# Asking for four of six spare weight places one half unit sooner, and using all six again in the last block's closing stage

## The edit

Half units 134 to 137 are asked for when 126 has been used, instead of 127; 138 and 139 are asked for as before. So that the first four lie in the part of `h` that is free by then (rows 0 to 3 of the eight), the spares are taken in turns from `h_hi` and `h_lo`. In the last block half units 146 to 151 go to the spares too, each when the one 12 before it has been used; 152 to 155 then go to the ring slots of 140 to 143, when those have been used.

```diff
     in_spares = [SPARE_AT + 6 + j for j in range(SPARES)]
+    in_last = [SPARE_AT + 18 + j for j in range(SPARES)]
...
             if i in in_spares:
                 where, opens = SLOTS + in_spares.index(i), True
+            elif b == NB - 1 and i in in_last:
+                where, opens = SLOTS + in_last.index(i), False
             elif i in in_keys:
...
-        spares = [t[:, 2 * j:2 * j + 2, :].rearrange("p a t -> p (a t)") for t in (h_hi, h_lo) for j in range(SPARES // 2)]
+        spares = [t[:, 2 * j:2 * j + 2, :].rearrange("p a t -> p (a t)") for j in range(SPARES // 2) for t in (h_hi, h_lo)]
...
-                    if i in (KEY_AT, SPARE_AT):
+                    if i in (KEY_AT, SPARE_AT - 1, SPARE_AT):
                         sp.wait_ge(s_half, HALVES + n)
-                        opening = first_key[2 * (b - 1):2 * b] if i == KEY_AT else first_spare[SPARES * (b - 1):SPARES * b]
+                        whole = SPARES * (b - 1)
+                        opening = {KEY_AT: first_key[2 * (b - 1):2 * b], SPARE_AT - 1: first_spare[whole:whole + 4],
+                                   SPARE_AT: first_spare[whole + 4:whole + SPARES]}[i]
                         for first in opening:
                             load_half(first)
```

## What the kernel has to compute

```python
def even_layer(x, norm_g, w_in, conv_w, pool_w, pool_scale, w_out):
    h = rmsnorm(x, norm_g)
    xa, bg, cg, gate_a, u, gate_b = split_cols(h @ w_in, EVEN_SIZES)
    ya = short_conv_mixer(xa, bg, cg, conv_w) * jax.nn.silu(gate_a)
    yb = pool_mixer(u, pool_w, pool_scale) * jax.nn.silu(gate_b)
    return x + jnp.concatenate([ya, yb], axis=-1) @ w_out

def odd_layer(x, norm_g, w_in, i_bias, f_bias, sinks, w_out):
    h = rmsnorm(x, norm_g)
    (cq, ck, cv, gate_c, dq, dk, dv, di, df, do, gate_d) = split_cols(h @ w_in, ODD_SIZES)
    yc = sliding_window_attention(cq, ck, cv, sinks) * jax.nn.silu(gate_c)
    yd = mlstm(dq, dk, dv, di + i_bias, df + f_bias) * jax.nn.sigmoid(do) * jax.nn.silu(gate_d)
    return x + jnp.concatenate([yc, yd], axis=-1) @ w_out
# the trunk: even_layer, odd_layer, final rmsnorm
```

## Where the time went without the edit

| | us |
|---|---|
| median of 3 runs (lowest to highest) | 1649.6 (1648.49 to 1652.66) |
| the profiled execution's own time | 1651.35 |
| its span in the trace | 1649.5 |
| TensorE matmuls busy | 1621.0 (98%) |
| VectorE busy | 973.3 (59%) |
| ScalarE busy | 492.3 (30%) |
| GpSimd busy | 507.7 (31%) |
| HBM traffic over the span | 245 GB/s |

### Its profile

One profiled execution on the slowest core, in us unless ns is written; L12 is line 12 of the kernel. 1 busy time (PEld: TensorE's weight loads), 2 busy tenths in 40 slices (PEclk: granted clock), 3 DMA queues, 4 the chain that ended last, 5 costly groups with the idle time before them and its releaser, 6 DMA issues.

```text
span 1649.5 us, 20925 instructions
## 1 busy us (share of the span) xinstructions
PE 1621.0 (98%) x7776; PEld 1348.7 (82%) x7776; DVE 973.3 (59%) x1623; ACT 492.3 (30%) x1205; POOL 507.7 (31%) x582
## 2 busy tenths in 40 slices
PE   8999999999999999999999999999999999999997
PEld 7888888778888888887788888888888888888886
DVE  2747336896534773689662276277774237446866
ACT  2001234452300133445330022345441012244632
POOL 9777675447536412343340001000043000100001
PEclk9999999999999999999999999999999999999999
DMA  8988688657888887775896567654498668754457
GB/s 272 341 290 271 223 299 249 212 169 258 298 311 300 314 316 239 254 254 181 318 346 200 194 233 285 201 170 141 142 372 301 192 192 295 254 185 146 133 189 291
DMA packets 184469, 405.47 MB, mean 246 GB/s; under 512 B 34704, under 2 KB 86416, under 8 KB 184368
## 3 DMA queue, kind: packets, MB, share of 16 engines
q1 hardware_dynamic: 162256, 378.85, 66.4%
q10 hardware_dynamic: 22112, 25.28, 5.0%
HBM read 309.64 MB, written 94.44 MB: 245 GB/s over the span
## 4 chain that ended last, share of the span: by engine, by line
PE 84%; DVE 9%; DMA 4%; ACT 1%; issue 1%; POOL 1%; SPq 0%; ACTq 0%; DVEq 0%; POOLq 0%
PE bank L785 12%; PE bank L787 12%; PE bank L786 12%; PE pair_a L785 5%; PE pair_a L787 5%; PE pair_a L786 5%; PE pair_b L785 4%; PE pair_c L785 4%; PE pair_c L787 4%; PE pair_c L786 4%; PE pair_b L787 4%; PE pair_b L786 4%; DMA h_lo<-split_weights 1%; PE pair_a L1169 1%; DMA slot<-split_weights 1%
## 5 line engine op out<-in xcount | busy, mean ns | idle before, releaser
L785 PE MATMUL bank<-h_hi,slot 128*128 128x512 f32 (+1 forms) x976 | 379.7, 389 | 5.5 <-DVE proj L2144 3.3
L787 PE MATMUL bank<-h_hi,slot 128*128 128x512 f32 (+1 forms) x976 | 378.3, 388 | 0.0
L786 PE MATMUL bank<-h_lo,slot 128*128 128x512 f32 (+1 forms) x976 | 377.9, 387 | 0.0
L785 PEld LDWEIGHTS bank<-h_hi,slot 128*128 128x128 f32 x976 | 184.3, 189 | 44.0 <-DVE proj L2144 5.5
L787 PEld LDWEIGHTS bank<-h_hi,slot 128*128 128x128 f32 x976 | 184.2, 189 | 37.9
L786 PEld LDWEIGHTS bank<-h_lo,slot 128*128 128x128 f32 x976 | 184.4, 189 | 36.1
L651 POOL TENSOR_TENSOR slot<-stages,slot 128x512 fp32r<-128x512 f32 x132 | 183.8, 1392 | 11.0
L622 POOL TENSOR_TENSOR rs<-sums,small 128x1 f32<-128x1 f32 x48 | 15.9, 332 | 537.9 <-ACT proj L1328 323.9
L649 POOL TENSOR_SCALAR slot<-stages 128x512 fp32r<-128x512 f32 x132 | 93.5, 708 | 107.6 <-issue 105.0
L786 PE MATMUL pair_a<-h_lo,slot 128*128 128x512 f32 x256 | 99.7, 389 | 0.0
L787 PE MATMUL pair_a<-h_hi,slot 128*128 128x512 f32 x256 | 99.6, 389 | 0.0
(11 more groups left out here) (460 smaller groups left out, 3555.7 us busy)
## 6 DMA issues: line engine op xcount, KB each, us to landing
slot<-split_weights SPq DMA_DIRECT2D x356, 512.0 KB, 4.3
split_weights<-slot SPq DMA_DIRECT2D x132, 512.0 KB, 4.3
slot<-combined_weights SPq DMA_DIRECT2D x76, 512.0 KB, 5.2
stages<-in_even_w_in SPq DMA_DIRECT2D x48, 256.0 KB, 3.9
stages<-in_odd_w_in SPq DMA_DIRECT2D x36, 256.0 KB, 3.8
stages<-in_even_w_out SPq DMA_DIRECT2D x32, 256.0 KB, 4.1
combined_weights<-keys SPq DMA_DIRECT2D x16, 512.0 KB, 4.1
combined_weights<-stages SPq DMA_DIRECT2D x32, 256.0 KB, 3.3
```

The lines of the kernel that those rows point to most:

```text
L785: t.matmul(dst, l_hi, r_hi, start=start, stop=False)
L786: t.matmul(dst, l_hi, r_lo, start=False, stop=False)
L787: return t.matmul(dst, l_lo, r_hi, start=False, stop=stop)
```

## Expected

The prediction took TensorE to bound the kernel, its matmuls busy 98% of the span. Its terms, 3.4 + 0.8 - 0.4 = 3.8 us saved, gave 1645.8 us, with a range of 1643.9 to 1648.6.

## On the chip

About level: a run takes 0.36% more time than it did.

| | us |
|---|---|
| median after, 6 runs (lowest to highest) | 1656.61 (1653.04 to 1659.86) |
| median before, 6 runs | 1651.07 (1648.49 to 1652.70) |
| ratio, 95% interval | 1.0036 (1.0022 to 1.0049) |
| span of the profiled execution, before and after | 1649.5 and 1655.2 |

A forecast was written before the change was run, and what follows sets the result against it.

The forecast's parts named there:

- The last product's wait: In the last block's closing stage, the final product waits for four late half units; all 3.4 us expected to go.
- The tail after it moves with TensorE: VectorE had idled 4.67 us before the add following the last product, so the tail should move with TensorE in full.
- The fourth spare's waits in blocks 1 and 2: The fourth spare half unit came late by 0.51 and 0.31 us; asking sooner should remove both, 0.8 us.
- Half unit 133 behind four spares: In all three blocks, half unit 133, formerly asked for before the spares, comes behind four; 0.4 us loss allowed in all.
- The prediction's strongest case for a slower kernel: Half unit 133 takes 10.9 us; TensorE waits 4.0 us in each of three blocks: 1657.4 us; slower by over 0.3%, chance 0.07.

## Looking back

### Why the prediction was wrong

The prediction was 1645.8 us with a range of 1643.9 to 1648.6, no clear change; the kernel took 1656.61 us against 1651.07 in the same comparison, 0.36% slower. The main cause of the loss is half unit 133, the last weight load that goes to the ring before the spares are used, in the closing stage of each block. Its slot comes free only when the stage begins. The change puts four spare loads ahead of it, all wanted later; it then landed 9.8, 9.8 and 7.4 us after its issue where TensorE allowed 6.6, 6.6 and 5.7, and TensorE waited 3.3, 3.2 and 1.7 us in the three blocks, 8.2 us in all. In the third, 0.9 us of the wait came from a late issue, as the queue was still issuing the spare loads when the stage began.

- **The last product's wait, forecast to go with 3.4 us: right.** Its 13 matmul starts took 2.94 us after and 6.42 before. With the second use of the places alone the last block's stage shrank from 41.55 to 38.04 us.
- **The tail after it moves with TensorE: right.** VectorE still waited for TensorE before the add that follows the product, 1.20 us instead of 4.67.
- **The fourth spare's waits in blocks 1 and 2, forecast to go with 0.8 us: right.** They are gone; from start to start they were 0.67 and 0.46 us, 1.1 us together.
- **Half unit 133 behind four spares, allowed 0.4 us in all: this is the step that failed.** It measured 8.2 us. The load was priced as if DMA had room for it. But in the five us from 804 on, in block 1, the DMA engines were busy at a share of 1.02 and moved 410 GB/s; in the kernel before, in the five us from 803 on, the share was 1.02 too. Stretch, busy time by engine, then granted clock, DMA share and GB/s, after and before:
```profile
804.00:809.00 5.00, 5.00 (x23) 4.13 (x23) 4.10 (x7) 2.27 (x5) 0.77 (x1) 1.00 1.02 410
```
```profile
803.00:808.00 5.00, 5.00 (x24) 4.14 (x23) 4.22 (x7) 2.27 (x5) 0.89 (x1) 1.00 1.02 362
```
At 410 GB/s each 512 KB ahead of a load is 1.28 us: four are 5.1 us, of 6.6 allowed, before its own 1.28 us and what else is in flight (an estimate). Asking for four loads sooner here mostly reordered a queue for engines that were already full. The bytes ahead are not all of it: in the 9.8 us about 4.0 MB moved, and by the rates before its issue at most about 3 MB of them were 133's own and those still ahead of it, so about 1 MB was of loads issued later (an estimate).
- **The prediction's strongest case for a slower kernel was this one.** It put 4.0 us in each of three blocks and 1657.4 us, and got a chance of 0.07. The prediction had the number in hand, 10.9 us for a spare's load before the change against 6.9 us until 133 is needed, and set it aside for an allowance that no row supported. The mechanism was the right one; that its time came so near to 1656.61 us is in part luck, for it forecast 7.8 us more where 5.5 were measured, and the waits were 8.2 us where it had 12.0.

That the loads ahead are what costs is shown by a change of their number: with two spares asked for sooner instead of four, half unit 133 landed within 6.6 us, no stage waited for a weight, and the ratio to the kernel before was 0.9988 (0.9977 to 0.9999). That the deadline of the load behind them matters is shown by keeping four early loads but putting 133 itself among them, with no ring load of the last block asked for behind loads wanted later: the last block's stage was then free of waits, and the ratio 0.9992 (0.9980 to 1.0005). In blocks 1 and 2 half unit 137, which then stood behind the early loads, waited 1.4 and 1.8 us. With the sooner request alone, without the second use, the kernel was slower by 0.84% (0.70 to 0.98). In blocks 1 and 2 the next block's x rows, 1 MB, also stood ahead of 133; with them asked for later its waits fell to 1.6 and 2.1 us, beside 2.1 in block 3, so they were a part of the difference between the blocks.

The Trainium skill, DMA: Bandwidth & Descriptors, section "Queues, rings and completion order", says that on each DMA engine the descriptors of a queue are consumed in ring order, though a later one may finish its write before an earlier one. The trace fits the first part: with four loads ahead 9.8 us, with two at most 6.6 us. No run here was made to test the second.

In the profiled execution 1.2 us more came after the wait in block 2: the six matmuls of half unit 133 took 2.72 us there and 1.49 in block 1, at a granted clock that had fallen. The stages together make +4.8 us, the second use's saving taken off. How much of the run-to-run spread after (1653.04 to 1659.86 us) is that clock was not settled. With the sooner request alone the clock fell after all three waits and cost about 4.5 us in the profiled execution; why it fell there each time is open.

### What to carry to other kernels

Before a load is asked for sooner, look at what the same queue issues right after it and when that is wanted: if the DMA engines are busy already, the load takes its time from the next one. Price each load put ahead by its bytes over the measured rate of that stretch, and compare with the slack of the load behind, the time from its issue to its first use. The price is rough: here two spare loads fewer ahead, 2.5 us by it, made the load land at least 3.2 us sooner, and two loads of x rows fewer took only 1.7 and 1.1 us off its waits. Loads should be issued in the order in which they are used, and a deeper lead (12 half units instead of 6 in the last stage, 3.5 us) is worth having only as long as it keeps that order.

### What the runs showed of the hardware

Waits for weights were followed by a lower TensorE clock in some cases and not in others. In the changed kernel the idle time of 3.14 us in block 1 left the granted clock at 1.00, and the one of 3.08 us in block 2 was followed by 0.66 in the next five us (stretch, busy time by engine, then granted clock, DMA share, GB/s):
```profile
810.00:820.00 10.00, 6.86 (x31) 5.36 (x30) 8.86 (x9) 3.47 (x4) 8.75 (x4) 1.00 1.03 412
...
1210.00:1215.00 5.00, 2.73 (x13) 1.91 (x11) 5.00 (x3) 1.40 (x3) 4.81 (x2) 1.00 1.03 415
1215.00:1220.00 5.00, 4.20 (x13) 3.36 (x13) 4.10 (x5) 2.03 (x2) 4.27 (x2) 0.66 1.03 409
```
The matmuls there started 0.43 us apart, against 0.23 before the wait, which is the lower of the clock's two levels, 1.2 instead of 2.4 GHz:
```profile
1216.40 0.63 PE L791 MATMUL pair_c<-slot,y_hi 128*128 128x512 f32 x1
1216.83 0.63 PE L792 MATMUL pair_c<-slot,y_lo 128*128 128x512 f32 x1
```
With the sooner request alone, an idle time of only 1.78 us in block 3 was also followed by a lower clock (0.83 over the ten us around it), while one of 1.56 us in the changed kernel was not. So a wait for weights can cost more than its idle time: here 1.2 us on top of 3.2.
